# Routing two token tiles at a time, and the fixed experts' rows picked already turned, in a float32 layer kernel

## The chip, the cores and the metric

The kernel runs on one core of one Trainium2 chip, all in float32. The metric is the device time of one execution in microseconds (us). Three runs of the kernel before gave 1902.53, 1906.17 and 1911.32 us, so the median is 1906.17 us.

## The reference, cut to what matters

Two blocks follow each other on 512 tokens of width 1024. The first is a state-space and convolution mixer with a squared-ReLU MLP. The second is a gated-delta and Fourier mixer, and after it a hierarchical mixture of experts. Only the end of the second block is touched by the change:

```python
x = x + mod_x[2] * mixer_output(fx, ox, zx, onorm_g, w_out)          # the last projection, 1024 x 1024
x = x + mod_x[5] * moe_ffn(modulate(rmsnorm_2(x, norm2_g), mod_x[3], mod_x[4]), ...)
return rmsnorm_2(x, final_g)

# moe_ffn: 4 groups of 8 experts, top-1 group, top-2 experts in it
pg = softmax(xf @ w_group + b_group);  g_top = top_k(pg, 1)
el = (xf @ w_router + b_router).reshape(n, 4, 8)[arange(n), g_top]
pe_top, e_top = top_k(softmax(el), 2)
wts = pg_top * pe_top / sum(pe_top)
# each expert, on the tokens that chose it (width 1024 -> 512 -> 1024)
hid = silu(xb @ w_gate[e]) * (xb @ w_up[e]);  y = hid @ w_down[e]
```

There are 32 experts, each with three 2 MB weight matrices, and all 32 are used.

## The kernel before, in words

The order of the work is written out by hand: each engine has its own instruction stream, and streams wait for each other on counting semaphores. Tokens are four tiles of 128, called k = 0 to 3, and lie in `res`. A float32 matmul leaves two records in the trace, one for each pass of its weights; a transpose leaves one.

**The last projection and the logits (line 986 on).** PE multiplies tile k with half h of the output weights in `mixed_half`, eight matmuls of 512 columns. DVE scales the result and adds it to `res` (L1608, L1610), and `x2_ready` counts these. For each tile, `logits(k)` then turns the tile with eight transposes (L1024), ACT copies them out of PSUM (L2314), and eight matmuls of 36 columns give the logits (L822). ACT squares each tile for the norm (L2306), takes one root for all four tiles (L797) and scales the tiles into `xm` (L2320).

**Routing on DVE (`dve_moe`, L2345 to L2408).** When the logits of all four tiles are there, DVE scales them and adds the bias, and finds the group and the two experts for all tiles at once. Its last result is `both` = `rt(10)`, a 0/1 table of 4 tiles x 32 experts (L2368). PE multiplies it with a strict triangle and with ones (L1045, L1046), DVE copies both results out (L2374) and sums over the tiles (L2377, L2379). This gives each token's place within its expert. Then come `picks` (L2383), one-hot matrices of 128 tokens x 64 places for each tile and each of the first three experts, which are called fixed (`FIXED` = 3). After them come the row indices (L2395) for the scatter, and the `order` in which the other experts are run, by load (L2401 to L2408).

**The fixed experts' rows.** For experts 0, 1 and 2, `pick(n)` (L2125) gathers their 64 rows: `picks` stands in the array as 64 columns of weights, and the tokens stream as 512 columns, two column halves side by side. ACT copies the rows out (L2190), `turn(n)` turns them with four transposes (L2010), and DVE scales and shifts them into `XG` (L2220, L2221). The other experts' rows are scattered to DRAM by POOL with an indirect DMA and read back block by block.

**The expert loop (`pe_experts`).** For each block of rows n: `gate_up(n)` (L2037, or L2018 for 32 rows), in its middle `hidden_turned(n-1)` (L2054), then `turn(n+1)`, then `down(n-1)` (L2061). 

**The weights.** SP loads each expert's gate, up and down matrix, called units 3q, 3q+1 and 3q+2 (L1860), into eight slots of 2 MB, in the order of the units. Units 0 to 7 are loaded during the mixer and the last projection. Unit u waits until unit u - 8 is released: gate and up by the end of `gate_up`, down by the end of `down` (`released`). Units 8 and 9 wait for `gate_up(0)`, unit 10 for `down(0)`, units 11 and 12 for `gate_up(1)`, unit 13 for `down(1)`, units 14 and 15 for `gate_up(2)`. As SP issues in order, 14 and 15 come after 13.

Of the kernel before, what the change touches and what calls it, by code (L numbers as in the profile page):

```python
# [56 lines left out]
ROUTED = {n: i + 1 for i, n in enumerate(("chosen", "picks", "idx", "order", "ovi", "late_hot", "gather", "late_gp", "late_half"))}  # L57
# [36 lines left out]
def dense_plan():  # L94
# [50 lines left out]
    unit("wp1", "DDDD" + "DD" + "AAD" + "D" + "AAD" + "D" + "AAD" + "AAD")  # L145
# [97 lines left out]
def program(nc, a, out):  # L243
# [13 lines left out]
    WPG = [(wp + k, wp + o) for k, o in enumerate((4, 5, 9, 13))]  # L257
    XTG = [(wp + o, wp + o + 1) for o in (6, 10, 14, 17)]
    LGG = [wp + o for o in (8, 12, 16, 19)]
    last_group["wp0"], last_group["wp1"] = WPG[3][0] + 1, WPG[3][1] + 1  # L260

    with ExitStack() as ctx:
# [111 lines left out]
        xm = [at(152, 4), at(156, 4), at(168, 4), at(188, 4)]  # L374
# [5 lines left out]
        picks = at(180, 3).rearrange("p (k i s) -> p k i s", k=KT, i=FIXED)  # L380
        HT = [at(190 + s, 1).rearrange("p (c n) -> p c n", c=2) for s in range(2)]
# [396 lines left out]
        NORM = {tag: i for i, tag in enumerate(("nc", "n3", "x1", "n5", "n6"))}  # L778
# [121 lines left out]
        def pe_second(pe):  # L900
# [116 lines left out]
            def logits(k):  # L1017

                pe.wait_ge(sem("x2_ready"), KT + k + 1)
                for i in range(2):  # L1020
                    g = XTG[k][i]
                    evacuated(pe, g - 4)
                    for c in range(4):
                        l = nc.tensor.transpose(PB[g % 4][:, c * P:(c + 1) * P], by_eight(res[:, k])[:, 4 * i + c], ident)  # L1024
                    l.then_inc(sem("group_done"), 1)
                evacuated(pe, XTG[k][1])
                pe.wait_ge(sem("wr_scaled"), 1)
                pe_group(pe, LGG[k], PB[LGG[k] % 4][:, 0:36], [x2T[k % 2][:, c] for c in range(KD)], [wr[:, c] for c in range(KD)])

# [4 lines left out]
            mixed(1)  # L1034
            logits(0)
            mixed(2)
            logits(1)
            mixed(3)
# [404 lines left out]
        def dve_second(dve, ch, do, bank):  # L1443
# [154 lines left out]
            def raw_logits(k):  # L1598

                V.tensor_copy(lg[:, k], bank(LGG[k])[:, 0:36]).then_inc(sem("dve_evac"), 1)  # L1600

            for h in range(2):
                for k in range(KT):
# [8 lines left out]
                    if h and k in (1, 2):  # L1612
                        raw_logits(k - 1)
            dve.wait_ge(sem("squares"), SQUARES["n5"] + KT)
            do(TS(st[:, 1, 0:KT], st[:, 0, 0:KT], 1.0 / D, EPS, ALU.mult, ALU.add))
            V.tensor_copy(st[:, 2, 0:KT], st[:, 1, 0:KT]).then_inc(sem("means"), 1)
            raw_logits(2)
            dve.wait_ge(sem("roots"), NORM["n5"] + 1)
            V.reciprocal(st[:, 4, 0:KT], st[:, 3, 0:KT]).then_inc(sem("n5_rstd"), 1)
            raw_logits(3)  # L1620
            evacuated(dve, LGG[3])
            dve_moe(dve, ch, do, bank, lg)
# [228 lines left out]
        def sp_experts(sp):  # L1851
# [42 lines left out]
            for q in range(FIXED, NE):  # L1894
                if q == QO:
                    over_overflow(sp, overflow)
                e = sp.value_load(order[0:1, q:q + 1], min_val=0, max_val=NE - 1)
                for m in range(3):
                    released(3 * q + m - 8)
                    load(3 * q + m, e)  # L1900
            for k in range(KT):
# [33 lines left out]
        def pool_experts(pool):  # L1935
# [71 lines left out]
        def pe_experts(pe):  # L2007
# [49 lines left out]
            def down_rows(i, s):  # L2057
                w = at(W_SLOT[i], 16).rearrange("p (k n) -> p k n", k=4)
                for j in range(4):
                    for h in range(2):  # L2060
                        l = nc.tensor.matmul(PB[6 + s][64 * h:64 * h + 64, :], HT[s][:, j % 2, 64 * (j // 2):64 * (j // 2) + 64],  # L2061
# [3 lines left out]
            def turn(n):  # L2065

                s = n % 2
                if n < FIXED:
                    pe.wait_ge(sem("xe_picked"), n + 1)
                else:  # L2070
                    pe.wait_ge(sem(f"xe_loaded{n % 4}"), ROWS_IN[n])
                if n >= 2:
                    pe.wait_ge(sem("e_xg"), n - 1)
# [25 lines left out]
            def down(n):  # L2099
# [6 lines left out]
                (down_rows if PARTS[n] == 2 else down_quarters)((3 * i + 2) % 8, s).then_inc(sem("e_down"), 1)  # L2106

            def overflow(b):
# [8 lines left out]
                down_rows(2, 0).then_inc(sem("ov_pe"), 1)  # L2117
# [46 lines left out]
        def act_experts(act):  # L2164
            def turned_hidden(n):
# [4 lines left out]
                nc.scalar.activation(HT[n % 2].rearrange("p c n -> p (c n)")[:, 0:w], PB[4 + n % 2][:, 0:w], ACT.Copy).then_inc(  # L2170
# [10 lines left out]
            def overflow(b):  # L2181
# [4 lines left out]
                nc.scalar.activation(HT[0].rearrange("p c n -> p (c n)"), PB[4][:, 0:256], ACT.Copy).then_inc(sem("ov_act"), 1)  # L2186

            for n in range(FIXED):
                act.wait_ge(sem("e_pick"), n + 1)
                nc.scalar.activation(XE[n], PB[4 + n][:], ACT.Copy).then_inc(sem("xe_picked"), 1)  # L2190
            for a0, b0 in SEGMENTS:
                for n in range(a0, b0):
                    if n == 1:
                        act.wait_ge(sem("scattered"), 16 * 2 * KT)
                        act.dma_start(fgb, a["final_g_2"].rearrange("(o d) -> o d", o=1).to_broadcast([P, D])).then_inc(
                            sem("fgb_loaded"), 16)
# [8 lines left out]
        def dve_experts(dve, do, between, first_only=False):  # L2205
# [96 lines left out]
        def act_moe(act):  # L2302
            act.wait_ge(sem("delta_update"), N_DVE["o", 1, NPAIR - 1])
            for k in range(KT):
# [3 lines left out]
                act.wait_ge(sem("squares"), SQUARES["n5"] + k + 1)  # L2308
                for i in range(2):
# [6 lines left out]
            act_root(act, KT, "n5")  # L2316
            act.wait_ge(sem("n5_rstd"), 1)
            act.wait_ge(sem("xs_zeroed"), 16 * ZPIECES)
            for k in range(KT):
# [18 lines left out]
        def dve_moe(dve, ch, do, bank, lg):  # L2338
# [5 lines left out]
            dve.wait_ge(sem("n5_rstd"), 1)  # L2344
            do(TT(lg, lg, over(st[:, 4, 0:KT], 36), ALU.mult))  # L2345
            do(TT(lg, lg, rb.unsqueeze(1).to_broadcast([P, KT, 36]), ALU.add))

            def first_max(x, best, names, n, eq, at_, hot_):

                do(V.tensor_reduce(best, x, AXX, ALU.max))  # L2350
                do(TT(eq, x, over(best, n), ALU.is_ge))
                do(STT(eq, eq, -64.0, row(names, n), ALU.mult, ALU.add))
                do(V.tensor_reduce(at_, eq, AXX, ALU.min))
                do(TS(at_, at_, 64.0, None, ALU.add))
                do(TT(hot_, row(names, n), over(at_, n), ALU.is_equal))

            gl, el = lg[:, :, 0:4], lg[:, :, 4:36]
            eqg, hotg = rt(2, 4), rt(7, 4)
            first_max(gl, T_(0), "gidx", 4, eqg, T_(1), hotg)
            TT(rt(3, 4), gl, over(T_(0), 4), ALU.subtract).then_inc(sem("moe_in"), 1)  # L2360
            do(TS(eqg, hotg, 1e30, -1e30, ALU.mult, ALU.add))
            elm, eq, hot1, hot2, both = rt(5), rt(6), rt(8), rt(9), rt(10)
            do(TT(elm.rearrange("p k (g e) -> p k g e", g=4), el.rearrange("p k (g e) -> p k g e", g=4),
                  eqg.unsqueeze(3).to_broadcast([P, KT, 4, 8]), ALU.add))
            first_max(elm, T_(3), "eidx", NE, eq, T_(7), hot1)
            do(STT(elm, hot1, -1e30, elm, ALU.mult, ALU.add))
            first_max(elm, T_(4), "eidx", NE, eq, T_(8), hot2)
            TT(both, hot1, hot2, ALU.add).then_inc(sem("routed"), 1)  # L2368
            TT(T_(5), T_(4), T_(3), ALU.subtract).then_inc(sem("moe_in"), 1)

            g = first_group["-cn"]
            before = rt(11)
            upto = rt(12)
# [866 lines left out]
```

## Time and profile before

| what | us |
|---|---|
| median of three runs | 1906.17 |
| the profiled execution | 1908.52 |
| its span, first to last instruction | 1907.0 |
| PE busy | 1692.7 (89%) |
| DVE busy | 991.9 (52%) |
| ACT busy | 298.0 (16%) |
| POOL busy | 522.5 (27%) |

The mean granted clock of TensorE is 0.933 of full speed. Moments are given in us from the start of the span. The last projection begins at 1260, the experts at 1348, and the weight stream ends close to 1880. PE is TensorE and PEld its weight load; DVE is VectorE, ACT ScalarE, POOL GpSimd and SP SyncE, with SPq for its DMA issues.

### The profile page before, as it was taken

How to read it: one execution, taken by the hardware profiler on the slowest of the kernel's cores; microseconds unless marked ns; L12 is line 12 of the kernel's file. 1: busy time of each engine (PE TensorE's matmuls, PEld its weight loads, DVE VectorE, ACT ScalarE, POOL GpSimd, SP SyncE). 2: the span in 40 equal slices, each digit the busy share in tenths (PEclk: the TensorE clock that was granted, in tenths of full speed). 3: DMA queues.
4: the chain of work that ended last, by engine and by line, in shares of the span. 5: the costliest groups of instructions: out<-in, count | busy, mean ns of one | idle time of the engine just before them, and what ended most of it. 6: DMA issues, size and time to landing. Idle time of an engine off the chain costs nothing.

```text
span 1907.0 us, 22984 instructions
## 1 busy us (share of the span) xinstructions
PE 1692.7 (89%) x8664; PEld 1053.2 (55%) x8664; DVE 991.9 (52%) x1806; ACT 298.0 (16%) x663; POOL 522.5 (27%) x460
## 2 busy tenths in 40 slices
PE   8999999998999999999999998899779887775345
PEld 4444444787888888887745567865323232232222
DVE  2598988338567654453679586462423322111115
ACT  2100010010222002210312345412200000000001
POOL 1344444253137433741000021100211122222120
PEclk9999999999999999998999997899899998887687
DMA  6968677862244445442111221262699999999996
GB/s 214 354 242 303 239 290 261 304 229 89 90 175 171 172 167 186 171 138 106 45 45 45 76 76 32 62 265 89 230 375 378 390 394 389 395 409 413 380 412 263
DMA packets 155435, 432.07 MB, mean 227 GB/s; under 512 B 23729, under 2 KB 31230, under 8 KB 146878
## 3 DMA queue, kind: packets, MB, share of 16 engines
q1 hardware_dynamic: 140367, 402.43, 56.2%
q0 software_dynamic: 10240, 22.17, 3.3%
q10 hardware_dynamic: 4720, 6.01, 1.0%
q8 instruction: 70, 1.15, 0.2%
q14 instruction: 38, 0.31, 0.1%
HBM read 337.16 MB, written 92.37 MB: 225 GB/s over the span
## 4 chain that ended last, share of the span: by engine, by line
PE 72%; DMA 13%; DVE 10%; issue 3%; ACT 2%; ACTq 1%; DVEq 0%; SPq 0%; POOLq 0%; POOL 0%
PE pb L648 26%; PE pb L822 20%; DMA arena<-in_w_up_dram 11%; PE pb L2037 7%; PE pb L2061 3%; PE pb L1090 3%; PE pb L986 3%; PE pb L2018 2%; PE pb L2027 1%; PE pb L2010 1%; PE pb L2125 1%; PE pb L2643 1%; PE pb L2589 0%; ACT arena L813 0%; PE pb L865 0%
## 5 line engine op out<-in xcount | busy, mean ns | idle before, releaser
L648 PE MATMUL pb<-arena 128*128 128x256 f32 x2464 | 535.3, 380 | 12.3 <-DVE arena L3068 6.0
L648 PEld LDWEIGHTS pb<-arena 128*128 128x128 f32 x2464 | 468.9, 191 | 78.6 <-issue 6.9
L822 PE MATMUL pb<-arena 128*128 128x512 f32 (+1 forms) x1136 | 467.0, 570 | 0.0
L822 PEld LDWEIGHTS pb<-arena 128*128 128x128 f32 x1136 | 213.8, 190 | 245.7 <-issue 241.6
L2037 PE MATMUL pb<-arena 128*64 128x512 f32 x640 | 156.4, 634 | 44.8 <-DMA arena<-in_w_up_dram 43.2
L2018 PE MATMUL pb<-arena 128*32 128x256 f32 x1088 | 82.2, 454 | 65.0 <-DMA arena<-in_w_up_dram 62.9
L746 DVE TENSOR_TENSOR arena<-arena,pb 128x512 f32<-128x512 f32 x98 | 67.4, 688 | 131.3 <-PE pb L648 130.0
L1967 POOL DMA_DIRECT2D expert_rows<-arena x96 | 48.8, 509 | 313.2 <-issue 276.9
L2037 PEld LDWEIGHTS pb<-arena 128*64 128x64 f32 x640 | 47.3, 145 | 135.7 <-issue 135.3
L2220 DVE TENSOR_TENSOR arena<-pb,sm 128x512 f32<-128x512 f32 x20 | 13.8, 692 | 177.8 <-PE pb L2010 177.8
L565 POOL TENSOR_TENSOR arena<-arena 128x1024 f32<-128x1024 f32 (+1 forms) x18 | 38.1, 2116 | 215.2 <-PE pb L648 166.2
L2018 PEld LDWEIGHTS pb<-arena 128*32 128x32 f32 x1088 | 39.2, 128 | 102.4 <-issue 89.6
L3139 DVE SCALAR_TENSOR_TENSOR pb<-arena,sc,pb 128x512 f32<-128x512 f32 x112 | 82.0, 755 | 3.0
L1463 DVE SCALAR_TENSOR_TENSOR arena<-arena,c 128x512 f32<-128x512 f32 (+1 forms) x112 | 79.9, 714 | 4.0
L3202 POOL TENSOR_TENSOR arena<-arena 128x512 f32<-128x512 f32 x32 | 37.4, 1170 | 161.0 <-DVE arena L2980 115.2
L2217 DVE TENSOR_TENSOR arena<-pb,sm 128x256 f32<-128x256 f32 x18 | 7.7, 425 | 126.7 <-PE pb L2010 126.7
L2061 PE MATMUL pb<-arena 128*64 128x512 f32 x320 | 73.1, 598 | 0.0
L1090 PE MATMUL pb<-arena 128*128 128x128 f32 x496 | 71.6, 305 | 1.0 <-DVE arena L1720 0.6
L1960 POOL DMA_DIRECT2D arena<-expert_rows x106 | 53.8, 507 | 58.6 <-issue 52.1
L1090 PEld LDWEIGHTS pb<-arena 128*128 128x128 f32 x496 | 66.8, 216 | 3.8 <-issue 1.5
L2170 ACT ACTIVATE arena<-pb 128x256 f32<-128x256 f32 (+1 forms) x38 | 12.7, 334 | 358.8 <-PE pb L2054 358.8
L986 PE MATMUL pb<-arena 128*128 128x512 f32 x128 | 55.9, 594 | 1.6 <-DVE arena L1593 1.6
(476 smaller groups left out, 1912.4 us busy)
## 6 DMA issues: line engine op xcount, KB each, us to landing
expert_rows<-zero SPq DMA_DIRECT2D x12, 6144.0 KB, 24.5
arena<-in_w_gate_dram SPq DMA_DIRECT2D x32, 2048.0 KB, 27.4
arena<-in_w_up_dram SPq DMA_DIRECT2D x32, 2048.0 KB, 22.1
arena<-in_w_down_dram SPq DMA_DIRECT2D x32, 2048.0 KB, 24.7
arena<-in_w_in_dram SPq DMA_DIRECT2D x16, 2048.0 KB, 9.2
arena<-in_w_ff_dram SPq DMA_DIRECT2D x16, 2048.0 KB, 10.8
arena<-in_w_mod_dram SPq DMA_DIRECT2D x12, 2048.0 KB, 7.9
arena<-in_w_out_dram SPq DMA_DIRECT2D x4, 2048.0 KB, 8.6
```

The lines of the kernel that those rows point to most:

```text
L648: ins = nc.tensor.matmul(bank[:, 256 * p:256 * p + 256], l[:, j, P * p:P * p + P], r[:, j], start=(j == 0), stop=(j == nk - 1))
L746: nc.vector.tensor_tensor(dst, x, in_two(seven_bank(name, m)), ALU.add).then_inc(sem("seven_dve"), 1)
L822: l = nc.tensor.matmul(o, lhs[i], rhs[i], start=(i == 0), stop=(i == n - 1))
L986: l = nc.tensor.matmul(wp_bank(k, h)[:], mix[c][:, k * P:(k + 1) * P], W[f"wp{h}"][:, c], start=(c == 0), stop=(c == 7))
L1090: l = nc.tensor.matmul(bank[:, h * P:(h + 1) * P], lhs(h), rhs(h), start=True, stop=True)
L1463: ins = TS(o, v, w, None, ALU.mult) if m == 0 else STT(o, v, w, o, ALU.mult, ALU.add)
L1960: pool.dma_start(XE[n % 4][o:o + m, 0:D // g], rows_of(xs, row, m, h, g)).then_inc(sem(f"xe_loaded{n % 4}"), 16)
L1967: pool.dma_start(rows_of(xs, row, m, h, g), YO[n % 2][o:o + m, 0:D // g]).then_inc(sem(f"ys_written{n % 2}"), 16)
L2018: l = nc.tensor.matmul(PB[2 + s][32 * h:32 * h + 32, 0:256].rearrange("p (g n) -> p g n", g=2), XG[s][:, k % 2, 32 * (k // 2):32 * (k // 2 ...
L2037: l = nc.tensor.matmul(PB[2 + s][64 * h:64 * h + 64, :].rearrange("p (g n) -> p g n", g=2), XG[s][:, k % 4, 64 * (k // 4):64 * (k // 4) + 64],
L2061: l = nc.tensor.matmul(PB[6 + s][64 * h:64 * h + 64, :], HT[s][:, j % 2, 64 * (j // 2):64 * (j // 2) + 64], w[:, j, 512 * h:512 * h + 512] ...
L3139: ins = STT(acc, W[name][:, k], s_col, acc, ALU.mult, ALU.add)
```

## The change

1. **Two tiles at a time.** The group and expert choice is a function of a range of tiles (`dve_route`), run for tiles 0 and 1 in the middle of the last projection, before DVE takes up the last half of tile 3, and for tiles 2 and 3 after their logits. Mean, root and reciprocal of the norm are split in the same way. One small operation is gone from each choice, and the scaling and bias of the logits are one operation that reads PSUM.
2. **Turns interleaved with the projection.** `logits` is split into `turned` and `logits`, and another piece of the projection stands between them for tiles 0 and 1.
3. **Counts summed on PE.** 14 small matmuls accumulate the sums over tiles in PSUM. Nine need only tiles 0 and 1 and stand before `logits(2)`. DVE reads the places from PSUM directly and copies the counts later.
4. **Rows picked already turned.** In `pick`, 128 x 128 pieces of the tokens stand in the array and `picks` streams, 64 columns. There are 32 matmuls for each fixed expert in place of 8, and no copy and no turn after them. `pick(1)` and `pick(2)` are cut in two and put around `gate_up(0)`, `down(0)` and `gate_up(1)`. The first row loads of POOL wait for the third pick.
5. ACT scales tile 0 early and the others last. The load of `final_g` moves from ACT's queue to SP's.

```diff
--- before.py
+++ after.py
             mixed(0)
             mixed(1)
+            turned(0)
+            mixed(2)
             logits(0)
-            mixed(2)
+            turned(1)
+            evacuated(pe, WPG[3][1] - 4)
+            mixed_half(3, 1, 0, 4)
             logits(1)
-            mixed(3)
+            mixed_half(3, 1, 4, 8).then_inc(sem("group_done"), 1)
+            turned(2)
+            turned(3)
+            pe.wait_ge(sem("routed"), ROUTED["half_chosen"])
+            counted(0, 0, True)
+            counted(1, 0)
+            counted(1, 1)
+            for k in range(2, KT + 1):
+                counted(k, 0)
+                counted(k, 1)
             logits(2)
             logits(3)
             pe.wait_ge(sem("routed"), ROUTED["chosen"])
-            g = first_group["-cn"]
-            evacuated(pe, g - 4)
-            both = rt(10).rearrange("p k e -> p (k e)")
-            nc.tensor.matmul(PB[g % 4][:, 0:P], C["up_s"], both, start=True, stop=True)
-            nc.tensor.matmul(PB[g % 4][:, P:2 * P], ones, both, start=True, stop=True).then_inc(sem("group_done"), 1)
+            counted(2, 2)
+            counted(3, 2)
+            counted(3, 3)
+            counted(KT, 2)
+            counted(KT, 3, False, True).then_inc(sem("group_done"), 1)
...
+            def counted(k, j, start=False, stop=False):
+
+                o = NE * k
+                return nc.tensor.matmul(PB[4][:, o:o + NE], C["up_s"] if j == k else ones, chosen[:, j], start=start, stop=stop)
...
+                    if h and k == 1:
+                        means(0, 2)
+                        rstds(0, 2, "n5", 1)
+                    if h and k == 2:
+                        logits(0)
+                        logits(1)
+                        evacuated(dve, LGG[1])
+                        dve_route(dve, do, lg, 0, 2)
+            means(2, 4)
+            rstds(2, 4, "n5_rest", 2)
+            logits(2)
+            logits(3)
             evacuated(dve, LGG[3])
-            dve_moe(dve, ch, do, bank, lg)
+            dve_route(dve, do, lg, 2, 4)
+            dve.wait_ge(sem("routed"), ROUTED["chosen"])
+            dve_moe(dve, ch, do, lg)
...
-                pool.wait_ge(sem("e_turn"), n + 1)
+                pool.wait_ge(sem("e_turn"), max(n + 1, FIXED))
...
-            def pick(n):
-
-                for k in range(KT):
-                    for h in range(2):
-                        l = nc.tensor.matmul(PB[4 + n][64 * h:64 * h + 64, :], picks[:, k, n], xm[k][:, 512 * h:512 * h + 512],
-                                             start=(k == 0), stop=(k == KT - 1))
-                l.then_inc(sem("e_pick"), 1)
-
-            evacuated(pe, first_group["-cn"])
+            def pick(n, lo, hi):
+
+                for c in range(lo, hi):
+                    o = P * (c % 4) + CAP * (c // 4)
+                    for k in range(KT):
+                        l = nc.tensor.matmul(PB[n % 2][:, o:o + CAP], xm[k][:, P * c:P * c + P], picks[:, k, n], start=(k == 0),
+                                             stop=(k == KT - 1))
+                if hi == KD:
+                    l.then_inc(sem("e_turn"), 1)
+
+            evacuated(pe, LGG[3])
             pe.wait_ge(sem("xm_ready"), KT)
             pe.wait_ge(sem("routed"), ROUTED["picks"])
-            pick(0)
-            pick(1)
+            pick(0, 0, KD)
+            pick(1, 0, 2)
+            gate_up(0, None)
+            pick(1, 2, KD)
+            hidden_turned(0)
+            pe.wait_ge(sem("e_xg"), 1)
+            pick(2, 0, 2)
+            down(0)
             for a0, b0 in SEGMENTS:
-                turn(a0)
-                if a0 == 0:
-                    pick(2)
-                for n in range(a0, b0):
+                if a0:
+                    turn(a0)
+                else:
+                    gate_up(1, None)
+                    pick(2, 2, KD)
+                for n in range(max(a0, 2), b0):
                     gate_up(n, (lambda: hidden_turned(n - 1)) if n > a0 else None)
                     if n + 1 < b0:
                         turn(n + 1)
...
-            for n in range(FIXED):
-                act.wait_ge(sem("e_pick"), n + 1)
-                nc.scalar.activation(XE[n], PB[4 + n][:], ACT.Copy).then_inc(sem("xe_picked"), 1)
...
                 for n in range(a0, b0):
+                    if n == 0:
+                        hidden(0)
                     if n + 1 < b0:
                         rows_in(n + 1)
-                    hidden(n)
+                    if n:
+                        hidden(n)
...
+            square(0)
+            turned(0)
+            square(1)
+            rooted(0, 2, "n5")
+            act.wait_ge(sem("xs_zeroed"), 16 * ZPIECES)
+            scaled(0)
+            turned(1)
+            square(2)
+            turned(2)
+            square(3)
+            turned(3)
+            rooted(2, 4, "n5_rest")
+            for k in range(1, KT):
+                scaled(k)
...
-            V.tensor_copy(at(160, 8)[:, P * 11:P * 13], bank(g)[:, 0:2 * P]).then_inc(sem("dve_evac"), 1)
-            evacuated(dve, g)
-            for k in range(1, KT):
-                do(TT(upto[:, k], upto[:, k], upto[:, k - 1], ALU.add))
-            tot = upto[:, KT - 1]
-            do(TT(before[:, 1:KT], before[:, 1:KT], upto[:, 0:KT - 1], ALU.add))
+            dve.wait_ge(sem("group_done"), g + 1)
             place = w32(7)[:, 0:KT * FIXED]
-            do(STT(place.rearrange("p (k i) -> p k i", k=KT), before[:, :, 0:FIXED], 1.0, both[:, :, 0:FIXED], ALU.add, ALU.mult))
+            counts = PB[4][:, 0:P].rearrange("p (k e) -> p k e", k=KT)
+            do(STT(place.rearrange("p (k i) -> p k i", k=KT), counts[:, :, 0:FIXED], 1.0, both[:, :, 0:FIXED], ALU.add, ALU.mult))
```

## Rows read from the trace of the kernel before

**Rows 1.** The page's part 4: the chain of work that ended last, by engine.

```profile
PE 72%; DMA 13%; DVE 10%; issue 3%; ACT 2%; ACTq 1%; DVEq 0%; SPq 0%; POOLq 0%; POOL 0%
```

**Rows 2.** Windows of the weight stream's start: stretch, length, busy time of each engine, clock, DMA.

```profile
1369.00:1383.00 14.00, 12.45 (x60) 4.50 (x60) 4.44 (x9) 1.06 (x3) 1.05 (x2) 1.00 0.99 345
1383.00:1394.00 11.00, 11.00 (x54) 3.60 (x50) 2.65 (x5) 0.77 (x2) 2.13 (x4) 1.00 0.95 328
...
1369.00:1401.00 32.00, 30.45 (x144) 10.52 (x144) 7.79 (x14) 2.21 (x6) 5.28 (x10) 1.00 0.99 351
1383.00:1879.00 496.00, 351.17 (x2707) 137.98 (x2703) 111.34 (x261) 23.66 (x71) 108.06 (x206) 0.85 1.00 395
```

**Rows 3.** Timeline of SP, its weight loads: start, length, line, operation, tile.

```profile
1368.90 0.38 SPq L1860 DMA_DIRECT2D arena<-in_w_down_dram  x1
...
1382.82 0.34 SPq L1860 DMA_DIRECT2D arena<-in_w_up_dram  x1
...
1394.38 0.33 SPq L1860 DMA_DIRECT2D arena<-in_w_up_dram  x1
```

**Rows 4.** DMA issues from 1240 on: queue, operation, count, KB each, us to landing.

```profile
expert_rows<-arena POOLq DMA_DIRECT2D x40, 128.0 KB, 6.4
...
arena<-in_final_g_dram ACTq DMA_DIRECT2D x1, 512.0 KB, 7.2
```

**Rows 5.** Timeline of PE, routing and picks: start, length, line, shape, count, idle before.

```profile
1319.27 1.98 PE L822 MATMUL pb<-rows,arena 128*128 128x36 f32 x16 [0.79 <-ACT arena L2314]
...
1333.62 3.62 PE L822 MATMUL pb<-rows,arena 128*128 128x36 f32 x16 [0.69 <-ACT arena L2314]
1344.38 0.79 PE L1045 MATMUL pb<-arena,cst 128*128 128x128 f32 x2 [7.13 <-DVE arena L2368]
...
1348.57 9.25 PE L2125 MATMUL pb<-arena 128*64 128x512 f32 x32 [2.97 <-DVE arena L2383]
1357.75 0.66 PE L2010 MATMUL pb<-cst,arena 128*128 128x128 f32 x4
1358.34 3.65 PE L2125 MATMUL pb<-arena 128*64 128x512 f32 x16
1361.82 7.04 PE L2037 MATMUL pb<-arena 128*64 128x512 f32 x32
```

**Rows 6.** Timeline of DVE in the same stretch.

```profile
1328.95 0.69 DVE L1610 TENSOR_TENSOR arena<-arena 128x512 f32<-128x512 f32 x1
...
1337.28 0.20 DVE L1600 COPY arena<-pb 128x36 f32<-128x36 f32 x1 [3.41 <-PE pb L822]
...
1340.37 0.29 DVE L2351 TENSOR_TENSOR arena<-arena,tk 128x128 f32<-128x128 f32 x1
...
1345.63 0.43 DVE L2374 COPY arena<-pb 128x256 f32<-128x256 f32 x1 [1.24 <-PE pb L1046]
...
1347.27 1.15 DVE L2383 SCALAR_TENSOR_TENSOR arena<-cst,arena 128x384 f32<-128x384 f32 x2
...
1358.52 0.69 DVE L2220 TENSOR_TENSOR arena<-pb,sm 128x512 f32<-128x512 f32 x1 [6.84 <-PE pb L2010]
```

**Rows 7.** Timeline of PE in the expert loop.

```profile
1390.68 3.65 PE L2061 MATMUL pb<-arena 128*64 128x512 f32 x16
```

**Rows 8.** Windows that show the granted clock (third column from the right).

```profile
1160.00:1178.00 18.00, 17.53 (x230) 15.42 (x227) 14.22 (x34) 14.00 (x47) 0.00 (x0) 0.50 0.01 2
...
1334.00:1336.00 2.00, 2.00 (x12) 2.00 (x11) 0.00 (x0) 2.00 (x2) 0.00 (x0) 0.50 1.02 434
...
1353.00:1355.00 2.00, 2.00 (x12) 0.70 (x10) 0.00 (x0) 0.57 (x1) 1.70 (x2) 1.00 0.82 330
```

**Rows 9.** Timeline of PE around a clock change in the mixer.

```profile
1062.70 3.72 PE L1090 MATMUL pb<-arena 128*128 128x128 f32 x16
1066.25 6.18 PE L822 MATMUL pb<-arena 128*128 128x512 f32 x14
```

**Rows 10.** The chain in order of time: a gate_up after a wait for weights.

```profile
1505.75 5.74 PE pb L2037 x16
```

More of the change, by code:

```diff
@@ L56 @@
 MAGIC = 12582912.0
-ROUTED = {n: i + 1 for i, n in enumerate(("chosen", "picks", "idx", "order", "ovi", "late_hot", "gather", "late_gp", "late_half"))}
+ROUTED = {n: i + 1 for i, n in enumerate(("half_chosen", "chosen", "picks", "idx", "order", "ovi", "late_hot", "gather", "late_gp", "late_half"))}
 SSM_MADE = {n: i + 1 for i, n in enumerate(("bhalf", "angles", "bbd", "cbd"))}
@@ L144, in dense_plan @@
     unit("wp0", "")
-    unit("wp1", "DDDD" + "DD" + "AAD" + "D" + "AAD" + "D" + "AAD" + "AAD")
+    unit("wp1", "DDDD" + "DD" + "AA" + "DD" + "AA" + "DD" + "AAAA" + "DD")
     unit("-cn", "D")
@@ L379, in program @@
         HB = [at(182 + s, 1) for s in range(2)]
-        picks = at(180, 3).rearrange("p (k i s) -> p k i s", k=KT, i=FIXED)
-        HT = [at(190 + s, 1).rearrange("p (c n) -> p c n", c=2) for s in range(2)]
+        picks = at(144, 3).rearrange("p (k i s) -> p k i s", k=KT, i=FIXED)
+        HT = lambda n: at(190 + n % 2 if n else 148, 1).rearrange("p (c n) -> p c n", c=2)
         YO = [at(160 + 2 * s, 2) for s in range(2)]
@@ L1015, in mixed, with turned @@
                 mixed_half(k, 1, 0, 8).then_inc(sem("group_done"), 1)
-            def logits(k):
+            def turned(k):
                 pe.wait_ge(sem("x2_ready"), KT + k + 1)
@@ L1025, in logits @@
                     l.then_inc(sem("group_done"), 1)
+            def logits(k):
                 evacuated(pe, XTG[k][1])
@@ L1596, in dve_second, with means, rstds, logits @@
             lg = at(160, 8)[:, 0:144].rearrange("p (k n) -> p k n", k=KT)
-            def raw_logits(k):
-                V.tensor_copy(lg[:, k], bank(LGG[k])[:, 0:36]).then_inc(sem("dve_evac"), 1)
+            def means(lo, hi):
+                dve.wait_ge(sem("squares"), SQUARES["n5"] + hi)
+                TS(st[:, 2, lo:hi], st[:, 0, lo:hi], 1.0 / D, EPS, ALU.mult, ALU.add).then_inc(sem("means"), 1)
+            def rstds(lo, hi, tag, n):
+                dve.wait_ge(sem("roots"), NORM[tag] + 1)
+                V.reciprocal(st[:, 4, lo:hi], st[:, 3, lo:hi]).then_inc(sem("n5_rstd"), 1)
+                dve.wait_ge(sem("n5_rstd"), n)
+            def logits(k):
+                STT(lg[:, k], bank(LGG[k])[:, 0:36], st[:, 4, k:k + 1], rb, ALU.mult, ALU.add).then_inc(sem("dve_evac"), 1)
             for h in range(2):
@@ L2303, in act_moe, with square @@
             act.wait_ge(sem("delta_update"), N_DVE["o", 1, NPAIR - 1])
-            for k in range(KT):
+            def square(k):
                 act.wait_ge(sem("x2_ready"), KT + k + 1)
@@ L2315, in act_moe, with rooted, scaled @@
                         sem("act_evac"), 1)
[L2316 to L2319, printed above, removed]
+            def rooted(lo, hi, tag):
+                act.wait_ge(sem("means"), NORM[tag] + 1)
+                nc.scalar.activation(st[:, 3, lo:hi], st[:, 2, lo:hi], ACT.Sqrt).then_inc(sem("roots"), 1)
+            def scaled(k):
+                act.wait_ge(sem("n5_rstd"), 1 if k < 2 else 2)
                 nc.scalar.activation(xm[k].rearrange("p (c q) -> p c q", c=KD), by_eight(res[:, k]), ACT.Copy,
                                      scale=st[:, 4, k:k + 1]).then_inc(sem("xm_ready"), 1)
+            square(0)
[12 more added lines that the diff above has]
+                scaled(k)
             act.wait_ge(sem("moe_in"), 1)
@@ L2336, in act_moe, with dve_route, first_max, dve_moe @@
                                      bias=st[:, 7, 0:1]).then_inc(sem("roots"), 1)
-        def dve_moe(dve, ch, do, bank, lg):
+        def dve_route(dve, do, lg, lo, hi):
+            V, n = nc.vector, hi - lo
+            TT, TS, STT = V.tensor_tensor, V.tensor_scalar, V.scalar_tensor_tensor
+            over = lambda x, w: x.unsqueeze(2).to_broadcast([P, n, w])
+            row = lambda name, w: C[name].unsqueeze(1).to_broadcast([P, n, w])
+            T_ = lambda m: tk[:, m, lo:hi]
+            part = lambda m, w=NE: rt(m, w)[:, lo:hi]
+            def first_max(x, best, names, w, eq, at_, hot_):
+                do(V.tensor_reduce(best, x, AXX, ALU.max))
+                do(TT(eq, x, over(best, w), ALU.is_ge))
+                do(STT(eq, eq, -64.0, row(names, w), ALU.mult, ALU.add))
+                do(V.tensor_reduce(at_, eq, AXX, ALU.min))
+                do(TT(hot_, eq, over(at_, w), ALU.is_equal))
+            gl, el = lg[:, lo:hi, 0:4], lg[:, lo:hi, 4:36]
+            eqg, hotg = part(2, 4), part(7, 4)
+            first_max(gl, T_(0), "gidx", 4, eqg, T_(1), hotg)
+            do(TS(eqg, hotg, 1e30, -1e30, ALU.mult, ALU.add))
+            elm, eq, hot1, hot2, both = part(5), part(6), part(8), part(9), part(10)
+            do(TT(elm.rearrange("p k (g e) -> p k g e", g=4), el.rearrange("p k (g e) -> p k g e", g=4),
+                  eqg.unsqueeze(3).to_broadcast([P, n, 4, 8]), ALU.add))
+            first_max(elm, T_(3), "eidx", NE, eq, T_(7), hot1)
+            do(STT(elm, hot1, -1e30, elm, ALU.mult, ALU.add))
+            first_max(elm, T_(4), "eidx", NE, eq, T_(8), hot2)
+            TT(both, hot1, hot2, ALU.add).then_inc(sem("routed"), 1)
+        def dve_moe(dve, ch, do, lg):
             V = nc.vector
@@ L2343, in dve_moe @@
             T_ = lambda n: tk[:, n]
[L2344 to L2355, printed above, removed]
```

78 lines of the change are left out of this document (31 added, 47 removed).

## The prediction

> **What bounds the kernel now.** I read the chain of waits first: PE holds 72% of it and DMA 13% [rows 1]. That average hides two stages, so I cut the end of the span into windows. From 1383 to 1879 the DMA queues are busy all the time (share 1.00) at 395 GB/s while PE works 351 of 496 us [rows 2]: there the weight stream sets the pace and PE waits for it. Ahead of 1369 it is the other way: eight slots are full and nothing may be loaded until PE releases one. The timeline of SP dates the releases: the first load after the pause (unit 8) goes out at 1368.90, when `gate_up(0)` ends, unit 10 at 1382.82 after `down(0)`, unit 13 at 1394.38 after `down(1)` [rows 3]. So everything ahead of 1369 counts one to one, and behind it the time is: when the stream last ran dry, plus bytes over bandwidth. The reader is to see that two dates matter, the end of `gate_up(0)` and the end of `down(1)`.
>
> How full is the stream before? Units 8 to 12 are 5 x 2.10 MB = 10.5 MB. The row traffic issued beside them is some six pairs of 128 KB and the 512 KB of `final_g`, 2.1 MB [rows 4]. 12.6 MB at the 351 GB/s of 1369 to 1401 [rows 2] take 36 us, so unit 12 is done at about 1405. Units 13 to 15 were issued 10 us before that, so the stream never runs dry. 1405 is the mark: a `down(1)` that ends later than this leaves a hole.
>
> **Routing: from the projection to the first pick.** The two waits of 0.79 us for ACT's copies of tiles 0 and 1 [rows 5] go, as a piece of the projection covers the copy: 1.6 us. It doesn't arrive. DVE chooses for tiles 0 and 1 before it takes up the last half of tile 3. That is 13 operations over 64 elements, which I put at 0.26 us each (0.29 and a gap for 128 elements, 0.20 for 36 [rows 6]), and 6 small ones at 0.2, together 4.6 us. It begins with the logits of tile 1 at about 1323.4 and ends at 1328.0. The two adds of 0.69 end at 1329.4, against 1329.6 before [rows 6]. PE then turns tile 3 (1.0), sums nine counts and does two sets of logits. Moving 36 columns, a weight load of 128 x 128 bounds these: 16 records take 1.81 us at the full clock (0.113 each) and 3.62 at the half (0.226) [rows 5]. The clock had fallen to half by 1334, and stayed there with PE 100% busy on such work [rows 8]. All at the full clock, the logits would end at 1336.1; all at half, at 1341.8; before, at 1337.2. I take counts full and logits half, 1339.7, since the fall came in just this place. After it DVE needs 0.3 and 4.6 for the other two tiles where it needed 7.1 from the copy of the logits to the table (1337.28 to 1344.38 [rows 5, 6]). PE needs ten records at 0.226, 2.3, where four took 1.25. DVE needs 0.2 and 1.15 (L2383) and gaps where copy, sums and picks took 2.9 [rows 6]. Together 8.8 after the logits, against 11.3. The first pick starts at 1348.5, as before (1348.57), with bounds 1344.9 and 1350.6: the counts and the half clock eat the 2.5 us that DVE saves.
>
> **The picks.** Before, a pick was 8 matmuls of 512 columns in pairs: 9.25 us for two of them, of which the first 4.4 ran at half clock, and 3.65 at the full clock [rows 5, 8]. Now it is 32 matmuls of 64 columns, each with a 128 x 128 weight load, 64 records. No row has this shape, so I bound it: at least the 0.113 of 36 columns, at most the 0.124 that 128 columns allow (half of 3.72/16 [rows 9]). I take 0.113, 7.2 us a pick at the full clock, 14.5 at half. That is twice the old price, and three turns of 0.66 with a copy of 0.6 ahead are all that goes.
>
> Which clock? The picks begin after some 9 us in which PE hardly works, so at half. The old ones, streaming 512 columns, had it back by 1353 [rows 8]. The new ones stream little for each weight load. What such work does to the clock: from 1160 to 1178 PE was busy 17.5 of 18 us with small matmuls and stayed at 0.50; at 1334 the same [rows 8]. On the other side, 16 records of 128 columns at half were followed by full speed [rows 9]. 64 columns lie between, nearer to the small ones, and I take the half clock. Then `pick(0)` and the first quarter of `pick(1)`, 80 records, take 18.1 us (9.0 at full), to 1366.6. `gate_up(0)` takes 7.04 [rows 5] and 2.0 more, as after a wait, where 16 records took 5.74 [rows 10] and not 3.5. It ends at 1375.6, against 1368.9.
>
> On this the Trainium skill speaks against the change: "TensorEngine Tiling (Array Packing)", Performance Considerations, advises to make the side of up to 64 columns the stationary one and to tile the columns, which is the old form. The rows agree, 3.65 us against 7.2.
>
> **From there to the end of `down(1)`**, at full clock: rest of `pick(1)` 5.4, turn of the hidden rows 0.4, a quarter of `pick(2)` 1.8, `down(0)` 3.65 [rows 7], `gate_up(1)` 7.0, rest of `pick(2)` 5.4, then a wait: `gate_up(2)` needs the gain on DVE, two operations of 0.69 [rows 6] and latency, 1.7, and nothing stands between. Behind it hang `hidden(1)` on DVE and every release. Then `gate_up(2)` with a turn 7.4, `turn(3)` 0.6, `down(1)` 3.65. Sum 37.0, so 1412.6, where it was 1394.3.
>
> **The stream.** Units 8 and 9 go at 1375.6, 10 at 1387, 11 and 12 at 1394; all have landed by about 1407, and the queues are dry until 1412.6. They begin again with three loads in flight at 345 GB/s in place of 395 for some 11 us [rows 2], 1.5 us lost. Against 1405: 1412.6 + 1.5 - 1405 = +9 us. From 1383 on the stream was full everywhere in windows of this size, so nothing absorbs it. POOL's row loads for blocks 4 to 6 now wait for the third pick (about 1401), but are wanted after 1413 and take about as long as the 6.4 us of a row store [rows 4]. ACT's exponentials come after the order, 20 us after the first pick, while PE still picks: free. `final_g` on SP's queue adds no bytes. The profiled execution took 1908.5 (span 1907.0 and 1.5 around it); with +9 it is 1917.5. It stood 2.4 over the median, so 1915.
>
> **Rivals.** (1) The picks bring the clock back after 4.4 us, as the old ones did. Then 19 records run at half and 61 at full, 11.3 for 18.1, and `gate_up(0)` starts warm: 8.8 us less, `down(1)` ends at 1403.8, at the mark. Result +0, 1906, down to 1902.5 if the first pick starts at 1344.9. For it: 128 columns did it. Against: the 18 us at 1160. The Trainium skill ("TensorE: Matmul & The Clock Gate", LDWEIGHTS) prices a weight load at its columns over 1.2 GHz, whatever the array's clock, 8.5 us for 80 records; the rows disagree, as 0.113 became 0.226 with the clock.
> (2) Faster: the early release decides. With (1)'s clock and a start at 1344.9, `gate_up(0)` ends at 1363.2, 5.7 us before 1368.9. If units 11 and 12 are still landing when `down(1)` ends, because few loads in flight move slowly, no hole opens and the whole 5.7 remain: 1900.5. Its point: the stream must last until about 1400. Against it: five loads from 1363 need 36 us only with all the row traffic, which now comes later.
> (3) Much slower: picks between the `gate_up`s let the clock fall too; 112 records at 0.226 add 12.7 us, +22, 1928. The small matmuls kept the clock only where it was low in the rows I have.
> (4) The change doesn't do what it says: half chosen early, nothing earlier. That is part of my forecast (start at 1348.5).
>
> **Numbers.** Forecast 0.55, its own range 1910 to 1921 (starts 1344.9 to 1350.6 and the clock's return in `gate_up(0)`, 0 to 4 us). Rival 1 0.2, rival 2 0.12, rival 3 0.07, and 0.06 for what I don't see. The range of 1900 to 1923 takes in rivals 1 and 2. About 0.5%, 9.5 us, can be told from no change: above 1915.7 lies half of the forecast, rival 3 and some of the rest, 0.4; below 1896.6 a part of rival 2 and of the rest, 0.1; between, 0.5.
>
> **What would show it.** The granted clock at 0.50 through `pick(0)`, 64 records in 14.5 us (7.2 would be rival 1); first pick near 1348; unit 8 issued near 1375 and unit 13 near 1412; a window of low DMA share just ahead of that. If unit 13 goes out by 1403, or the DMA share stays at 1.00 from unit 8 on, the forecast is wrong.

## The result, and the profile after

The median of eight runs after is 1918.77 us (1913.71 to 1920.23); eight runs of the kernel before, with the first three among them, give 1908.12 (1902.53 to 1911.32). The ratio is 1.0051, 95% interval 1.0038 to 1.0064: 9.7 us slower, 7.3 to 12.2. The prediction was 1915, 9 us over before. The time is inside the range and the direction is right; two terms behind it were wrong by 4 to 5 us each and cancelled, so it is luck that 9 us stand against 9.7.

The profiled execution has a span of 1918.7 us. It was already 1.42 us late at the first expert load, ahead of all changed work (1251.93; before, the same load went out at 1250.51), so 1.4 us are taken off its dates where they are compared (called net).

PE's timeline of the changed kernel answers to [rows 5, 7]:

```profile
1316.01 1.87 PE L822 MATMUL pb<-rows,arena 128*128 128x36 f32 x16
...
1333.13 3.74 PE L822 MATMUL pb<-rows,arena 128*128 128x36 f32 x32
1341.76 2.34 PE L1038 MATMUL pb<-arena,cst 128*128 128x32 f32 x10 [4.88 <-DVE arena L2439]
1345.71 17.30 PE L2167 MATMUL pb<-arena 128*128 128x64 f32 x80 [1.61 <-DVE arena L2455]
1362.94 9.59 PE L2081 MATMUL pb<-arena 128*64 128x512 f32 x32
1372.46 5.57 PE L2167 MATMUL pb<-arena 128*128 128x64 f32 x48
...
1390.37 5.57 PE L2167 MATMUL pb<-arena 128*128 128x64 f32 x48
1397.50 3.65 PE L2081 MATMUL pb<-arena 128*64 128x512 f32 x16 [1.56 <-issue]
...
1405.62 3.65 PE L2106 MATMUL pb<-arena 128*64 128x512 f32 x16
```

The first line is eight logits matmuls (two records each) with no wait ahead of them: the copies of ACT are hidden. Both last sets of logits ran at the full clock, 32 records in 3.74 us. L1038 are the last five counts, with 4.88 us of idle PE ahead. L2167 are the new picks: the first 80 records took 17.30 us, while 48 later ones took 5.57. `gate_up(0)` (L2081, 32 records) took 9.59 where it took 7.04. The 1.56 us ahead of 1397.50 are `gate_up(2)` waiting for the gain: the profile names no releaser, but by the program it is DVE, and its second operation there (L2267, 0.69 us from 1396.71) ends at 1397.40.

DVE's timeline, one operation of the half choice, the last add of tile 3 and the picks' making [rows 6]:

```profile
1326.79 0.23 DVE L2427 TENSOR_TENSOR arena<-arena,tk 128x64 f32<-128x64 f32 x1
...
1329.46 0.69 DVE L1644 TENSOR_TENSOR arena<-arena 128x512 f32<-128x512 f32 x1
...
1344.41 1.15 DVE L2455 SCALAR_TENSOR_TENSOR arena<-cst,arena 128x384 f32<-128x384 f32 x2
```

Windows of the changed kernel; the clock is the third column from the right, then DMA share and GB/s [rows 8, 2]:

```profile
1348.00:1360.00 12.00, 12.00 (x58) 12.00 (x58) 2.69 (x3) 0.00 (x0) 8.18 (x8) 0.50 0.73 288
1392.00:1396.00 4.00, 3.94 (x36) 3.81 (x35) 0.02 (x1) 0.00 (x0) 0.00 (x0) 1.00 0.96 382
```

```profile
1400.00:1404.00 4.00, 4.00 (x20) 1.29 (x18) 0.00 (x0) 0.38 (x1) 1.20 (x3) 1.00 0.94 313
1404.00:1408.00 4.00, 4.00 (x22) 1.48 (x20) 2.13 (x4) 0.38 (x1) 0.00 (x0) 1.00 0.26 88
1408.00:1412.00 4.00, 4.00 (x20) 1.29 (x18) 0.69 (x1) 0.00 (x0) 1.05 (x3) 1.00 0.43 119
1412.00:1416.00 4.00, 4.00 (x20) 1.26 (x18) 0.00 (x0) 0.38 (x1) 1.04 (x2) 1.00 1.02 417
```

PE was busy 12.00 of 12 us on picks and stayed at half; at 1392 the same work, begun at the full clock, kept it. From about 1405 until unit 13 goes out at 1409.32 the weight stream had nothing to do (in finer windows the DMA share is 0.01 from 1406 to 1408 and 0.00 from there to 1409.5), in a place where before it never stopped: the stream ran dry. SP's timeline says why [rows 3]:

```profile
1372.58 0.38 SPq L1899 DMA_DIRECT2D arena<-in_w_down_dram  x1
...
1383.62 0.34 SPq L1899 DMA_DIRECT2D arena<-in_w_up_dram  x1
...
1409.32 0.33 SPq L1899 DMA_DIRECT2D arena<-in_w_up_dram  x1
...
1499.73 0.34 SPq L1899 DMA_DIRECT2D arena<-in_w_gate_dram  x1
```

Unit 8 is late by 2.3 us (net of the 1.4), unit 10 is 0.6 early, unit 13 is late by 13.5, and unit 30 by 9.0. Behind that the shift stays, at every tenth unit from 40 to 90 between 6.9 and 11.2, and is 10.3 at the last load and in the span (11.7 less 1.4). So unit 30 stands for the end to within some 2 us.

### The profile page after: what moved, and what is told of

Read it like the earlier page. It is cut to its first block, busy times and chain, and to the rows that moved or that the text cites. A ratio compares the mean times of both kernels' runs of the same rounds, so it can differ in the third digit from the quotient of the medians.

```text
span 1918.7 us, 23306 instructions
## 1 busy us (share of the span) xinstructions
PE 1716.6 (89%) x8820; PEld 1083.3 (56%) x8820; DVE 992.7 (52%) x1817; ACT 296.1 (15%) x661; POOL 521.4 (27%) x460
## 4 chain that ended last, share of the span: by engine, by line
PE 73%; DMA 12%; DVE 10%; issue 2%; ACT 1%; ACTq 1%; DVEq 0%; SPq 0%; POOLq 0%; POOL 0%
PE pb L648 26%; PE pb L822 20%; DMA arena<-in_w_up_dram 11%; PE pb L2081 7%; PE pb L2106 3%; PE pb L1113 3%; PE pb L986 3%; PE pb L2061 2%; PE pb L2167 2%; PE pb L2071 1%; PE pb L2053 1%; PE pb L2665 1%; PE pb L2719 0%; DMA expert_rows<-arena 0%; PE pb L865 0%
## 5 line engine op out<-in xcount | busy, mean ns | idle before, releaser
L2081 PE MATMUL pb<-arena 128*64 128x512 f32 x640 | 158.2, 641 | 38.9 <-DMA arena<-in_w_up_dram 37.3
L2081 PEld LDWEIGHTS pb<-arena 128*64 128x64 f32 x640 | 47.7, 147 | 130.8 <-issue 130.3
L2266 DVE TENSOR_TENSOR arena<-pb,sm 128x512 f32<-128x512 f32 x20 | 13.8, 691 | 183.7 <-PE pb L2053 153.7
## 6 DMA issues: line engine op xcount, KB each, us to landing
arena<-in_w_ff_dram SPq DMA_DIRECT2D x16, 2048.0 KB, 10.8
```

The lines of the kernel that those rows point to most:

```text
L2081: l = nc.tensor.matmul(PB[2 + s][64 * h:64 * h + 64, :].rearrange("p (g n) -> p g n", g=2), XG[s][:, k % 4, 64 * (k // 4):64 * (k // 4) + 64],
```

## The experiments

Each was timed in turns with the kernel before. The dates are of the profiled executions, net of how late the first expert load was; the last columns are medians in us and ratios to before. The ratios are over all executions, the dates of one each, and that one can lie far from its median: 1905.60 us against 1911.03 in e3, 1918.63 against 1912.97 in e6, 1910.39 against 1903.44 in e9, 4.3 over in e2 and 4.3 under in e7.

| run | unit 8 | unit 13 | unit 30 | median | ratio (95%) |
|---|---|---|---|---|---|
| changed kernel | +2.3 | +13.5 | +9.0 | 1918.77 | 1.0051 (1.0038 to 1.0064) |
| e1 routing only | -3.9 | -3.9 | -3.8 | 1906.39 | 0.9984 (0.9972 to 0.9995) |
| e2 picks only | +6.1 | +19.1 | +13.8 | 1921.58 | 1.0057 (1.0041 to 1.0073) |
| e3 changed, PE kept busy | -9.5 | +3.2 | -1.1 | 1911.03 | 1.0009 (0.9995 to 1.0023) |
| e4 routing, PE kept busy | -7.4 | -7.4 | -7.4 | 1902.03 | 0.9963 (0.9951 to 0.9975) |
| e5 unit 13 put off 5 us | -2.5 | +3.0 | -0.5 | 1911.77 | 1.0024 (1.0009 to 1.0039) |
| e6 unit 13 put off 12 us | 0.0 | +12.4 | +8.9 | 1912.97 | 1.0034 (1.0018 to 1.0051) |
| e7 early gate_up | -10.8 | -9.0 | -7.8 | 1901.87 | 0.9975 (0.9962 to 0.9987) |
| e8 as e7, PE not kept busy | -7.3 | -5.5 | -7.2 | 1905.05 | 0.9977 (0.9964 to 0.9990) |
| e9, e4 again | -1.6 | -1.6 | -3.4 | 1903.44 | 0.9973 (0.9959 to 0.9988) |
| e10, e7 again | -10.8 | -9.0 | -7.8 | 1900.05 | 0.9958 (0.9943 to 0.9973) |

**Which half of the change loses?** e1 keeps the new routing and brings the old picks back, with DVE's two small operations that feed ACT's exponentials moved ahead of the counts and the picks in banks 5 to 7.

```diff
--- changed kernel
+++ e1
+            def pick(n):
+                for k in range(KT):
+                    for h in range(2):
+                        l = nc.tensor.matmul(PB[5 + n][64 * h:64 * h + 64, :], picks[:, k, n], xm[k][:, 512 * h:512 * h + 512], ...)
+                l.then_inc(sem("e_pick"), 1)
...
+            pick(0)
+            pick(1)
+            turn(0); pick(2)   # then the loop as before, with ACT's copies of XE
```

> The changed kernel's routing (two tiles at a time, counts summed on TensorE) with the picks of before: 64 columns of one-hot weights, tokens streaming, copy and turn. Theory A (the picks are the whole loss, the routing is worth its 4 us): the first pick starts near 1344 to 1345 in the time of before, gate_up(0) ends about 4 us earlier, the weight stream never runs dry, time 4 us under before, about 1904, ratio 0.998. Theory B (the reordered projection and the half choice cost as much as they save): time as before or above, ratio 1.000 or more.

Measured 0.9984. The first pick starts at 1344.24 and `gate_up(0)` ends near 1365:

```profile
1344.24 9.75 PE L2170 MATMUL pb<-arena 128*64 128x512 f32 x32 [1.54 <-DVE arena L2451]
...
1357.99 7.04 PE L2081 MATMUL pb<-arena 128*64 128x512 f32 x32
```

This is theory A: the routing by itself moves every release 3.9 us forward, and the time follows (3.1 us, 1.0 to 5.3).

e2 is the other half: the kernel before with the new `pick`, its order around `gate_up` and `down`, and what belongs to them (places of `picks` and `HT`, the load of `final_g`, POOL's wait for the third pick).

```diff
--- before
+++ e2
-            pick(0)
-            pick(1)
+            pick(0, 0, KD)
+            pick(1, 0, 2)
+            gate_up(0, None)
+            pick(1, 2, KD)
... # and on as in the changed kernel
```

> The picks of the changed kernel and their interleaving with gate_up and down, on the routing of before. Theory A: 80 records of 64 columns at the half clock, 17 to 18 us, gate_up(0) ends near 1375 where it was 1369, unit 13 is issued near 1412 and the stream runs dry ahead of it; time 11 to 13 us over before, ratio 1.006 to 1.007, a little slower than the changed kernel. Theory B (the picks are free, only a late start would matter): ratio near 1.000.

Measured 1.0057, with 17.30 us of picks again:

```profile
1348.76 17.30 PE L2128 MATMUL pb<-arena 128*128 128x64 f32 x80 [2.96 <-DVE arena L2393]
1365.99 9.24 PE L2042 MATMUL pb<-arena 128*64 128x512 f32 x32
```

The new picks with their order carry the whole loss, 10.9 us (7.8 to 13.9). No run has the new picks in the old order, so what the order alone costs is not shown.

**Is it the clock?** e3 is the changed kernel with idle work for PE (matmuls whose results nobody uses), three of 512 columns ahead of the wait for the table and two ahead of the picks; e4 is e1 with the same.

```diff
+            def kept_busy(n):
+                for i in range(n):
+                    nc.tensor.matmul(PB[7][:], ones, res[:, 0, 0:512], start=True, stop=True)
...
+            kept_busy(3)
             pe.wait_ge(sem("routed"), ROUTED["chosen"])
...
+            kept_busy(2)
             pe_experts(pe)
```

> The changed kernel with five matmuls of 512 columns that compute nothing used, three ahead of PE's wait for the table and two ahead of the first pick, so that PE does not idle before the picks. Theory A (the half clock is what makes the picks dear, and the dates of the releases set the time): clock 1.00 in the picks, 80 records in 9 us instead of 17.3, gate_up(0) 7.0 instead of 9.6, unit 13 issued 9 us earlier, before the stream would run dry; 8 to 12 us less than the changed kernel, ratio to before 0.996 to 1.001. Theory C (a 128 x 128 weight load takes its time whatever the clock): the picks keep their 17 us and the ratio stays at 1.005 or above. If the early release alone decides, even 5 us under before.

```profile
1343.75 9.09 PE L2174 MATMUL pb<-arena 128*128 128x64 f32 x80
1352.77 7.09 PE L2088 MATMUL pb<-arena 128*64 128x512 f32 x32
```

The same 80 records took 9.09 us and `gate_up(0)` 7.09: 10.7 us were the clock's. Theory C (a weight load takes its time whatever the clock) is refuted. The time fell by some 8 us, from a ratio of 1.0051 to 1.0009 (0.9995 to 1.0023), yet its median did not fall below before, though in the profiled execution unit 8 went out 9.5 us earlier than there. The window says where that head start went:

```profile
1392.00:1398.00 6.00, 6.00 (x32) 2.11 (x30) 2.13 (x4) 0.38 (x1) 0.00 (x0) 1.00 0.09 29
1398.00:1404.00 6.00, 6.00 (x30) 1.94 (x28) 0.69 (x1) 0.38 (x1) 2.09 (x4) 1.00 0.86 303
```

Units 8 to 12 had landed, and the stream stood still until `down(1)` released unit 13 at 1398.01. This refutes the prediction's rival 2: of the 9.5 us of an early release alone, unit 30 keeps 1.1 and the last load 3.2, and the median shows none.

> Run e1 with the same five idle matmuls. Theory A: the two picks run at the full clock, 7.2 us instead of 9.3, so 2 us on top of e1 less what the idle matmuls delay: ratio 0.996 to 0.998. If the clock is no matter, as e1 or up to 2 us worse.

Measured 0.9963 and, in e9, 0.9973. With the old picks all releases move together, and in e4 they go out 7.4 us earlier than before. The 3.5 us over e1 are the clock's: the two picks ran in 7.09 us in place of 9.75, and they began 0.9 us earlier. The medians lie 4.4 and 3.0 us under e1's, the ratios 4 and 2 us.

> The kernel of e4 again, on the same chip as e7's: its first ratio was 0.9963. The profiles put the units behind the 30th 1 to 1.5 us later than in e7 at equal starts. If the early gate_up of e7 brings anything, this is 1 to 3 us over e10; if not, the two agree.

e9's profiled execution lost the clock for a stretch where e4's, of the same kernel, kept it:

```profile
1335.41 7.02 PE L822 MATMUL pb<-rows,arena 128*128 128x36 f32 x32
...
1350.61 7.09 PE L2177 MATMUL pb<-arena 128*64 128x512 f32 x32
```

The logits took 7.02 us where e4 has 3.74, the picks had the full clock again (7.09) behind the idle matmuls, and the releases stand 5.7 us behind e4's. So whether and when the clock falls changes from one execution to the next. The kernel before does it too: its last 16 records of logits took 3.63 us in the profile shown [rows 5] and 1.98 in e5, where the same code runs up to there:

```profile
1339.06 1.98 PE L822 MATMUL pb<-rows,arena 128*128 128x36 f32 x16 [0.78 <-ACT arena L2321]
```

This is a noise of some us, up to 6, in every single date of the table; the ratios average over it.

**Does only unit 13 count?** e5 and e6 are the kernel before with 6 or 14 idle matmuls behind `down(0)`, so that units 8 to 12 keep their dates, and unit 13 and all of PE's work behind it go later.

```diff
--- before
+++ e5 (6), e6 (14)
                     if n > a0:
                         down(n - 1)
+                    if n == 1:
+                        put_off(14)      # 14 idle matmuls of 512 columns
```

> The kernel before with 6 matmuls of 512 columns that compute nothing used, 5.2 us, behind down(0): the first releases stay where they are, only what follows, unit 13 first, goes out 5 us later, at 1399.6. Theory A (a delay counts only where the stream runs dry, which the runs so far put at a unit 13 of about 1400): no loss, ratio 0.999 to 1.001. Theory D (each us that PE is late counts in full): +5.2 us, ratio 1.0027.

> The same with 14 matmuls, 12.2 us: unit 13 at 1406.6. Theory A: 6.3 us over before, ratio 1.0033, and a window of low DMA share ahead of 1406. Theory D: +12.2 us, ratio 1.0064. If the stream never ran dry in the changed kernel for this reason: 1.000.

e6 met theory A: +0.34% (6.5 us, 3.4 to 9.7) for 12.4 us, against 0.64% if each us counted. The hole is there, and it opens at about 1402:

```profile
1398.00:1402.00 4.00, 4.00 (x22) 1.26 (x18) 0.00 (x0) 0.38 (x1) 0.00 (x0) 1.00 1.00 423
1402.00:1406.00 4.00, 4.00 (x22) 1.48 (x20) 2.13 (x4) 0.39 (x1) 0.00 (x0) 1.00 0.10 41
1406.00:1410.00 4.00, 4.00 (x20) 1.15 (x16) 0.69 (x1) 0.00 (x0) 1.59 (x4) 1.00 0.61 176
```

e5 missed: +0.24% (0.09 to 0.39) where theory A expected 0. Its profiled execution ran 5.5 us late from ahead of the changed part; net of that, and with the logits at the full clock, unit 8 is 2.5 early and unit 13 3.0 late. The stream did not run dry:

```profile
1396.00:1399.00 3.00, 3.00 (x17) 1.05 (x14) 0.00 (x0) 0.25 (x1) 0.00 (x0) 1.00 1.02 337
1399.00:1402.00 3.00, 3.00 (x17) 1.11 (x17) 2.14 (x4) 0.13 (x1) 0.00 (x0) 1.00 1.07 438
1402.00:1405.00 3.00, 3.00 (x18) 1.01 (x14) 0.69 (x1) 0.00 (x0) 1.05 (x2) 1.00 1.00 426
1405.00:1409.00 4.00, 4.00 (x22) 1.26 (x18) 0.00 (x0) 0.38 (x1) 1.05 (x2) 1.00 1.01 428
```

Unit 30 is 2.0 us late against unit 8 here, with no hole in the stream, but 0.5 early against before; the last load is 0.2 late. So this profile does not hold the measured 4.6 us (1.7 to 7.4) behind the idle matmuls. Where they come from stays open. They may lie ahead of the edit, as the 5.5 us of this one execution do; no run dates that part in the others. The interval holds theory D's 5.2 too. e3 speaks against theory D in its full size: unit 13 3.2 late, unit 30 1.1 early.

The profiles of the four kernels in which the stream ran dry give nearly one number. The date of unit 13 less the shift of unit 30 is 1398.9 in the changed kernel, 1399.7 in e2, 1398.7 in e3 and 1397.9 in e6: with a dry stream the shift is the date of unit 13 less about 1398.8, to within 1 us. e5, by the same sum, gives 1397.9, so this date ruled there too, though its windows show no hole. At the last load the four lie 4 us apart (1396.6 to 1400.8), so as a rule for the whole time it holds no closer than that. In e1, e4 and e9, where every release moved by about the same, the time of the profiled execution follows them all, to within 2 us.

**A better version.** e7 is e4 with the second pick cut around `turn(0)`, and the third between `turn(1)` and `gate_up(1)`, where PE had stood idle for 1.55 us. POOL waits for the third pick ahead of its row loads, and `picks` has another place.

```diff
--- e4
+++ e7
             pick(0)
-            pick(1)
+            pick(1, 0, 2)     # tiles 0 and 1
+            turn(0)
+            pick(1, 2, KT)
...
                     if n + 1 < b0:
                         turn(n + 1)
+                    if n == 0:
+                        pick(2)
```

> Run e4 (routing of the changed kernel, picks of before, PE kept busy) with the second pick cut around turn(0) and the third put between turn(1) and gate_up(1): gate_up(0) starts 7.8 us after the first pick and not 11.1, unit 13 stays where it is (1387). Theory A: the stream starts 3.3 us earlier and still doesn't run dry (its mark moves to 1390), so 3 us less than e4, ratio 0.9945 to 0.995. If unit 13's date alone decides: as e4, 0.9963.

> The kernel of e7 again beside e4's: its first ratio was 0.9975, where 0.995 was expected. In its profile the stream ran dry ahead of unit 10, at 1373, since units 8 and 9 had landed by 1371. Expected 0.995 to 0.9965; above 0.9965 the early gate_up brings nothing that can be measured.

Measured 0.9975, where theory A expected 0.9945 to 0.995, a miss, and 0.9958 again, inside what was expected by then. The kernel of e4 gave 0.9963 and 0.9973. Beside each other, e10 lies 3.4 us under e9, but the means of the two pairs of ratios agree at 0.997: no difference that can be told. Unit 8 went 3.4 us earlier than in e4, but unit 30 only 0.5. The head start went into a second hole, ahead of unit 10, which `down(0)` releases 15.7 us behind unit 8:

```profile
1357.00:1369.00 12.00, 12.00 (x57) 4.01 (x56) 2.13 (x4) 1.37 (x4) 2.22 (x4) 1.00 1.01 377
1369.00:1381.00 12.00, 12.00 (x58) 4.19 (x58) 2.83 (x5) 1.15 (x3) 2.13 (x4) 1.00 0.82 280
1381.00:1393.00 12.00, 12.00 (x57) 4.08 (x58) 3.14 (x6) 0.77 (x2) 2.10 (x4) 1.00 1.04 404
```

```profile
1357.43 0.38 SPq L1906 DMA_DIRECT2D arena<-in_w_down_dram  x1
...
1373.16 0.34 SPq L1906 DMA_DIRECT2D arena<-in_w_up_dram  x1
```

> Run e7 without the five idle matmuls, so that the first picks run at the half clock again. If the clock of the first picks is worth its 2.5 to 4 us here as it was between e1 and e4: 2 to 4 us over e7, ratio 0.998 to 0.9995. If the idle matmuls only cost or do nothing in this order: as e7.

e8 is e7 without its idle matmuls. It gave 0.9977, 1905.05 against 1900.05 for e10 on the same chip. The means of the two sets of twelve differ by 3.7 us, give or take 2.7, so the clock is worth something here too; how much is not settled, as the intervals of the ratios overlap (0.9964 to 0.9990, 0.9943 to 0.9973) and unit 30 differs by only 0.6 us between the profiles. Both e4 and e7 beat both kernels, each in two runs: 5 to 8 us under before (ratios 0.9958 to 0.9975).

## Why the prediction was right, and where it was not

- **What decides.** Right: the dates of the releases and a stream that runs dry ahead of unit 13. The window at 1404 shows it, e6 makes the same hole alone.
- **The picks.** Right in the step that I gave the most argument: cold clock through `pick(0)` and a quarter of `pick(1)`, 17.3 us for 18.1; full clock later, 5.57 for 5.4; `gate_up(0)` 9.59 for 9.0. Two readings behind it were off: rows 5 show 1.98 us for the 16 records that I put at 1.81 (that is from their start to the start of what follows), and half of 3.72/16 is 0.116, not 0.124. The sum goes by 0.113, and 0.114 was measured. By the rule of the Trainium skill on weight loads ("TensorE: Matmul & The Clock Gate", LDWEIGHTS) the 80 loads would be 8.5 us at either clock, an estimate, as its formula names none. e3 (9.09) and the changed kernel (17.30) show that in these float32 kernels the price follows the clock. The Trainium skill's advice on tiling ("TensorEngine Tiling (Array Packing)", Performance Considerations), to let the side of 64 stand in the array and tile the columns, holds: 80 records of the new form are 1.25 picks in 9.09 us, 7.3 each, against 7.09 for two of the old at the same clock.
- **The first pick.** Wrong: 1344.3 (net), not 1348.5. The step that held the counts full and the logits at half failed here; the clock fell at about 1337, behind the logits. They ended at 1335.5 (net), my bound for the full clock being 1336.1, and the 8.8 us from there to the first pick came as forecast. e9, another execution with this routing, had logits of 7.02 us and the counts at half as well, so they ended at 1340.9 (net), near my other bound of 1341.8: I took for a rule what changes from one to the next. DVE's part was right, 0.26 us from one operation over 64 elements to the next, and the last add of tile 3 ended at 1328.7 (net), 0.7 us before the forecast. The 4.2 us fell to the routing; e1 shows them as its gain.
- **To `down(1)`.** 36.7 us from the end of `gate_up(0)`, forecast 37.0. So unit 13 went at 1407.9 (net) for 1412.6, early by the first pick's 4.2 and 0.5 from smaller terms.
- **The mark.** Wrong by as much the other way. I put the end of unit 12 at 1405 and the new start's loss at 1.5, so a dry stream cost unit 13's date less 1403.5. The runs say less 1398.8. In e6 the stream was dry at a little over 1402, so by that one estimate 3 us of it are the landing of unit 12, put too late from a mean rate and a count of row transfers, and some 2 the start from empty, which cost 3 to 4 where I had 1.5. With the true mark the forecast of 1412.6 would have been +14, and with both true, 1407.9 - 1398.8 = +9.1, the 9.0 that unit 30 shows (e2, e3 and e6 without this kernel give 1398.7, so its own date hardly enters).
- **Rivals.** Rival 1 (the clock comes back under the picks) did not happen: 12 us of picks at 0.50. It gave +0 for a unit 13 at 1403.8; by the measured mark that date would have cost +5. e3, where idle matmuls keep the clock, has unit 13 at 1397.6 (net) and a ratio of 1.0009. Rival 2 is refuted by e3, rival 3 by the window at 1392 (clock 1.00 in picks that began at the full clock).

## What to carry to other kernels

Where a stream is fed by a few slots, write down the date of every release and ask of each how much the stream still holds then: moving one release earlier is worth little if the next one isn't moved too, and e3 and e7 each lost a head start that way. Putting the small side of a product into the moving operand fills the array with weight loads; here that took twice the time, and behind an idle stretch, at the half clock, twice again. When two errors of 4 us cancel, only the dates inside the profile tell it. And one profile is one execution: before a date in it is called an effect, set it against the median.

## What the runs showed of the hardware

- A float32 record with 128 x 128 weights and 64 moving columns takes 0.114 us at the full clock (9.09/80) and 0.216 at half (17.30/80): the time goes with the array's clock, and loads fill it (12.00 of 12 us at 1348).
- The same work keeps the full clock when it begins there (1392 in the changed kernel) and doesn't bring it back from half in 17 us. I had not expected one kind of work to do both.
- Weight transfers that begin on an empty queue cost 3 to 4 us against a queue that never stopped, an estimate: the stream was dry at a little over 1402 in e6, and unit 30 goes as if it had been 1398.8.
- The clock fell at about 1331 in one execution of a kernel (e9) and stayed full through the logits in another of the same (e4); the logits took 7.02 us and 3.74.
